# Memory keys and values computed in the cross stage, four gate blocks in the recurrent tail, and compact decay masks, in a two-layer hybrid decoder

**Profile.** One profiled execution on the slowest core, in us unless ns is written; L12 is line 12 of the kernel. 1 busy time (PEld: TensorE's weight loads), 2 busy tenths in 40 slices (PEclk: granted clock), 3 DMA queues, 4 the chain that ended last, 5 costly groups with the idle time before them and its releaser, 6 DMA issues.

```text
span 1902.0 us, 30949 instructions
## 1 busy us (share of the span) xinstructions
PE 1719.9 (90%) x14064; PEld 1242.0 (65%) x14064; DVE 591.3 (31%) x993; ACT 445.9 (23%) x766; POOL 0.2 (0%) x4
## 2 busy tenths in 40 slices
PE   7988999988999998989998678998999999797887
PEld 7577778866999866778887544555555555353443
DVE  2443224724555245331374221201111120112122
ACT  2401333335343230122244311111111111111112
POOL 0000000000000000000000000000000000000000
PEclk9999999988999999999999679998999999898989
DMA  7203223432555321232234349996887968799995
GB/s 314 100 35 133 100 100 117 146 121 100 198 176 192 133 100 42 96 131 108 93 135 174 155 168 416 389 347 250 348 308 301 350 255 349 266 418 398 416 405 236
DMA packets 60967, 409.71 MB, mean 215 GB/s; under 512 B 4368, under 2 KB 4752, under 8 KB 27920
## 3 DMA queue, kind: packets, MB, share of 16 engines
q1 hardware_dynamic: 60528, 406.07, 55.2%
q10 hardware_dynamic: 288, 1.31, 0.2%
HBM read 406.31 MB, written 1.05 MB: 214 GB/s over the span
## 4 chain that ended last, share of the span: by engine, by line
PE 81%; DVE 6%; DMA 4%; issue 4%; ACT 4%; SPq 0%; DVEq 0%; ACTq 0%
PE ps L552 79%; PE ps L573 3%; DMA ring<-stream 2%; DVE arena L1637 2%; DMA pairs_first<-stream 1%; DMA pairs_last<-stream 1%; DVE arena L1634 1%; ACT arena L1379 1%; ACT arena L1322 0%; DVE arena L2023 0%; ACT arena L1389 0%; DVE x L1637 0%; DVE arena L1679 0%; DVE arena L1761 0%; DMA par<-params 0%
## 5 line engine op out<-in xcount | busy, mean ns | idle before, releaser
L552 PE MATMUL ps<-ring,arena 128*64 128x256 f32 (+3 forms) x3504 | 341.7, 382 | 46.6 <-issue 32.9
L1637 DVE TENSOR_TENSOR arena<-arena,ps 128x512 f32<-128x512 f32 (+3 forms) x190 | 110.8, 583 | 750.4 <-ACT arena L1595 607.8
L552 PEld LDWEIGHTS ps<-ring,arena 128*64 128x64 f32 (+1 forms) x3504 | 181.1, 129 | 173.9 <-issue 117.7
L552 PE MATMUL ps<-hT,ring 128*128 128x256 f32 x1216 | 282.7, 390 | 3.0 <-ACT arena L1379 2.5
L552 PEld LDWEIGHTS ps<-hT,ring 128*128 128x128 f32 x1216 | 233.6, 195 | 42.4 <-ACT arena L1379 7.4
L552 PE MATMUL ps<-arena 64*64 64x64 f32 (+7 forms) x2152 | 175.0, 268 | 17.1 <-DVE arena L1637 4.6
L552 PE MATMUL ps<-h_parts,gate_up_w 128*128 128x256 f32 x1440 | 179.8, 285 | 5.3 <-DVE gate_up_w L1637 4.9
L552 PEld LDWEIGHTS ps<-h_parts,gate_up_w 128*128 128x128 f32 x1440 | 177.9, 193 | 8.7 <-issue 6.2
L552 PE MATMUL ps<-pairs_last,arena 128*64 128x256 f32 (+3 forms) x1672 | 158.3, 377 | 16.7 <-issue 15.4
L552 PE MATMUL ps<-pairs_first,arena 128*64 128x256 f32 (+3 forms) x1672 | 159.3, 378 | 12.0 <-issue 10.6
L552 PEld LDWEIGHTS ps<-arena 64*64 64x64 f32 (+4 forms) x2152 | 136.7, 156 | 46.6 <-issue 23.7
(11 more groups left out here) (234 smaller groups left out, 1256.6 us busy)
## 6 DMA issues: line engine op xcount, KB each, us to landing
ring<-stream SPq DMA_DIRECT2D x78, 1536.0 KB, 6.4
ring<-stream SPq DMA_DIRECT2D x44, 2048.0 KB, 11.0
pairs_first<-stream SPq DMA_DIRECT2D x22, 2048.0 KB, 10.9
pairs_last<-stream SPq DMA_DIRECT2D x22, 2048.0 KB, 10.9
ring<-stream SPq DMA_DIRECT2D x44, 1024.0 KB, 7.4
pairs_first<-stream SPq DMA_DIRECT2D x22, 1024.0 KB, 6.8
pairs_last<-stream SPq DMA_DIRECT2D x22, 1024.0 KB, 6.7
con<-consts SPq DMA_DIRECT2D x1, 2299.0 KB, 22.3
```

What stands on the lines that cost most here:

```text
L552: return pe.matmul(o, a, b, start=start, stop=stop, skip_group_check=True)
L1637: return dve.tensor_tensor(o, a, b, op)
```

**Old kernel.**

| what | value |
|---|---|
| measured, median of 3 runs | 1903.0 us (1900.67 to 1904.34) |
| profiled execution: its own time, span | 1903.75 us, 1902.0 us |
| busy: TensorE matmul, its weight load, VectorE, ScalarE | 1719.9, 1242.0, 591.3, 445.9 us |
| mean granted TensorE clock | 0.948 |
| from HBM over the span | 406.31 MB, 214 GB/s |
| rwkv of layer 0, first matmul to last chunk (from the chain) | 68 to 161 us |
| nsa, pool and gla of layer 0 | 177 to 322 us |
| cross of layer 0 with the norm ahead of it | 401 to 446 us |
| expert stage, from the end of cross in layer 1 | 1076 to 1902 us |
| the same norm: from the end of the residual add of the merge's first half to the first transpose | 402.2 to 404.5 us |
| 1220 to 1240 us: TensorE busy, DMA share | 20.00 of 20 us, 0.93 |
| 1700 to 1720 us: TensorE busy, DMA share | 15.97 of 20 us, 1.02 |

**Reference program.**

```python
for l in range(2):
    h = rms_norm(x, norm_mix[l])
    pA, pB, pC, pD = split(h @ w_in[l])
    o = [nsa_mixer(pA), pool_mixer(pB), rwkv7_mixer(pC), gla_mixer(pD)]       # each (256, W)
    x += sum(sigmoid(h @ w_gate[l, i] + b_gate[l, i]) * (o[i] @ w_branch[l, i]) for i in range(4)) @ w_out[l]
    hc, mem_n = rms_norm(x, norm_ca[l]), rms_norm(mem, mem_norm)
    q = hc @ w_ca_q[l]
    k, v = split(mem_n @ w_ca_kv[l])                # memory keys and values, (256, 256) each
    x += softmax(q k^T / 8) v @ w_ca_o[l]           # 4 heads of 64
    x += swiglu(norm(x)) if l == 0 else top2_of_8_experts(norm(x))
# rwkv7 inside: per head a state S (64 x 64); S = S * w - (S kk) b + v k; y = S r
# gla inside: chunks of 16 tokens, 4 heads; new = state * exp(blast) + k_end^T v
```

**Patch.** The keys of the memory go into the norm ahead of cross (first half) and behind the queries (second half), the values behind the scores. Four of the gate blocks, until now in nsa, go into the recurrent tail in their place, so each of the last three attention units of nsa has fewer blocks between its steps; `gate_octet` and `gate_block` renumber them and the weight blocks follow in the stream. The decay products are computed for the two 64-token halves only, into separate banks, and the masks shrink from 256 to 128 columns, with half as many VectorE operations; the products of the chunk loop that read the masked tiles contract over 64 rows instead of 128. The 12 columns of attention gates are transposed out of an input chunk that is computed anyway. The products of gla are put in another order. In the expert stage the first two slots change places, the load of the second pair waits for the memory values, and once per expert a load waits until the next expert has begun.

```diff
-                return (more_first, more_last)[g % SLOTS]
+                return (more_last, more_first)[g % SLOTS]
...
             sp.wait_ge(merged_out, 2 * TT)
-            for g in range(2):
-                gate_up_pair(g)
-                down_pair(g)
+            gate_up_pair(0)
+            down_pair(0)
+            sp.wait_ge(mem_done, 4)
+            gate_up_pair(1)
+            down_pair(1)
             for g in range(2, SLOTS):
                 sp.wait_ge(slab_read, n_slabs - 2 * (SLOTS - 1 - g))
                 gate_up_pair(g)
                 down_pair(g)
             for g in range(SLOTS, N_PAIRS):
+                if (g - SLOTS) % PAIRS == PAIRS - 1:
+                    sp.wait_ge(expert_begun, (g - SLOTS) // PAIRS + 2)
                 sp.wait_ge(pair_done, g - SLOTS + 1)
                 gate_up_pair(g)
...
             def norm(k):
+                if k % 3 == 2:
+                    memory_keys(k // 3, 0)
...
-                for b in range(6):
+                for b in PROJECT_ORDER:
                     if b == 4:
-                        w = slab(FIRST_SLAB[l] + 2)[:, OCT:2 * OCT]
+                        pe.wait_ge(proj_act, 4 * l + 2)
                         for tt in range(TT):
-                            for kc in range(KC):
-                                m = mm(bank(4)[:, tt * 12:(tt + 1) * 12], hT[:, kc, tt * P:(tt + 1) * P],
-                                       w[:, kc * P + MISC_GATES:kc * P + MISC_GATES + 12],
-                                       kc == 0, kc == KC - 1)
+                            m = turn(bank(4)[:, tt * P:(tt + 1) * P], pfm[:, FM_MISC, tt * P:(tt + 1) * P])
                         m.then_inc(proj_done, 1)
                         continue
...
-                    pe.wait_ge(proj_act, 4 * l + 3)
+                    pe.wait_ge(proj_act, 4 * l + 4)
...
-                    if n:
-                        gate(l, 3 + 3 * n)
-                    gate(l, 4 + 3 * n, 1 if n else 0)
+                    gate(l, 8 + 2 * n)
                     turn_probs(u, P * (tt + 1))
-                    gate(l, 5 + 3 * n)
+                    if n < 3:
+                        gate(l, 9 + 2 * n)
...
                 pe.wait_ge(gl_dve, 7 * l + 4)
                 for tt in range(TT):
-                    for h in range(4):
-                        for n in range(8):
+                    for n in range(8):
+                        for h in range(4):
                             m = mm(bank(4 + tt)[32 * h:32 * h + 32, n * HD:(n + 1) * HD],
                                    gl_k8[:, tt, n, 32 * h:32 * h + 32],
                                    ptm[:, tt, TM_GV + h * HD:TM_GV + (h + 1) * HD])
                 pe.wait_ge(gl_dve, 7 * l + 5)
                 for hp in range(2):
                     for tt in range(TT):
+                        o = [bank(6)[h2 * HD:(h2 + 1) * HD, hp * 256 + tt * P:hp * 256 + (tt + 1) * P]
+                             for h2 in range(2)]
                         for h2 in range(2):
                             h = 2 * hp + h2
-                            o = bank(6)[h2 * HD:(h2 + 1) * HD, hp * 256 + tt * P:hp * 256 + (tt + 1) * P]
-                            mm(o, ptm[:, tt, TM_GV + h * HD:TM_GV + (h + 1) * HD], gl_att[:, tt, h, :],
+                            mm(o[h2], ptm[:, tt, TM_GV + h * HD:TM_GV + (h + 1) * HD], gl_att[:, tt, h, :],
                                True, False)
-                            for n in range(8):
-                                m = mm(o[:, n * C_GL:(n + 1) * C_GL], gl_s[:, 8 * tt + n, :],
+                        for n in range(8):
+                            for h2 in range(2):
+                                h = 2 * hp + h2
+                                m = mm(o[h2][:, n * C_GL:(n + 1) * C_GL], gl_s[:, 8 * tt + n, :],
                                        gl_q[:, h, tt * P + n * C_GL:tt * P + (n + 1) * C_GL], False, n == 7)
...
             def memory_keys(l, cc):
                 if cc == 0:
-                    pe.wait_ge(fill_copied, 10 * (l + 1))
+                    pe.wait_ge(x_tile, 5 * l + 1)
                     pe.wait_ge(mem_ready, KC)
-                w = octet(l, O_KV + cc)
+                w = octet(l, O_KEYS[cc])
                 for kc in range(KC):
                     m = mm(bank(4)[:, cc * 256:cc * 256 + 256], w[:, kc * P:(kc + 1) * P], memT[:, kc, :],
                            kc == 0, kc == KC - 1)
                     m.then_inc(mem_done, 1)
 
             def memory_values(l):
+                pe.wait_ge(x_tile, 5 * l + 2)
                 for kc in range(KC):
-                    w = octet(l, O_KV + 2 + kc // 4)[:, (kc % 4) * 256:(kc % 4 + 1) * 256]
+                    w = octet(l, O_VALUES + kc // 4)[:, (kc % 4) * 256:(kc % 4 + 1) * 256]
                     for mt in range(2):
-                        m = mm(bank(5 + mt)[:, 0:256], memT[:, kc, mt * P:(mt + 1) * P], w,
+                        m = mm(bank(6 + mt)[:, 0:256], memT[:, kc, mt * P:(mt + 1) * P], w,
                                kc == 0, kc == KC - 1)
...
-                for tt in range(TT):
-                    for hp in range(2):
-                        kr = rw_kr[:, hp, :, :, tt * P:(tt + 1) * P].rearrange("p a b t -> p (a b) t")
-                        m = mm(bank(2 * tt + hp), rw_bt[:, hp, tt * P:(tt + 1) * P], kr)
-                m.then_inc(rw_pe, 1)
+                for which, keys in ((0, rw_bt), (1, rw_kt)):
+                    for tt in range(TT):
+                        for hp in range(2):
+                            for half in range(2):
+                                tok = slice(tt * P + half * C_RW, tt * P + (half + 1) * C_RW)
+                                o = bank(2 * which + tt)[64 * half:64 * half + 64, hp * 256:(hp + 1) * 256]
+                                kr = rw_kr[:, hp, :, :, tok].rearrange("p a b t -> p (a b) t")
+                                m = mm(o.rearrange("p (a t) -> p a t", a=4), keys[:, hp, tok], kr)
+                    m.then_inc(rw_pe, 1)
                 fill(l, 5)
-                pe.wait_ge(rw_dve, 7 * l + 5)
-                for tt in range(TT):
-                    for hp in range(2):
-                        kr = rw_kr[:, hp, :, :, tt * P:(tt + 1) * P].rearrange("p a b t -> p (a b) t")
-                        m = mm(bank(2 * tt + hp), rw_kt[:, hp, tt * P:(tt + 1) * P], kr)
-                m.then_inc(rw_pe, 1)
-                pe.wait_ge(rw_dve, 7 * l + 6)
+                pe.wait_ge(rw_act, 8 * l + 5)
...
                         mm(o, rw_kr[:, h // 2, h % 2, 0, tok], rw_s[:, ch % 2, h // 2, :], True, False)
-                        m = mm(o, rw_ak[:, tt, h // 2, h % 2, 0, rows], rw_v[:, tt, h * HD:(h + 1) * HD],
+                        m = mm(o, rw_ak[rows, tt, h // 2, h % 2, 0, :], rw_v[rows, tt, h * HD:(h + 1) * HD],
                                False, True)
...
-                    for h in range(4):
-                        o = bank(2)[(h % 2) * HD:(h % 2 + 1) * HD, (h // 2) * 256 + ch * C_RW:
-                                    (h // 2) * 256 + (ch + 1) * C_RW]
-                        mm(o, rw_s[:, ch % 2, h // 2, :], rw_kr[:, h // 2, h % 2, 1, tok], True, False)
-                        mm(o, rw_v[:, tt, h * HD:(h + 1) * HD], rw_ak[:, tt, h // 2, h % 2, 1, rows],
-                           False, False)
-                        m = mm(o, rw_u[:, h * HD:(h + 1) * HD], rw_ab[:, tt, h // 2, h % 2, 1, rows],
-                               False, True)
+                    for hp in range(2):
+                        o = [bank(2)[h2 * HD:(h2 + 1) * HD, hp * 256 + ch * C_RW:hp * 256 + (ch + 1) * C_RW]
+                             for h2 in range(2)]
+                        for h2 in range(2):
+                            mm(o[h2], rw_s[:, ch % 2, hp, :], rw_kr[:, hp, h2, 1, tok], True, False)
+                        for h2 in range(2):
+                            mm(o[h2], rw_v[rows, tt, (2 * hp + h2) * HD:(2 * hp + h2 + 1) * HD],
+                               rw_ak[rows, tt, hp, h2, 1, :], False, False)
+                        for h2 in range(2):
+                            m = mm(o[h2], rw_u[rows, (2 * hp + h2) * HD:(2 * hp + h2 + 1) * HD],
+                                   rw_ab[rows, tt, hp, h2, 1, :], False, True)
                     m.then_inc(seq_pe, 1)
                 pe.wait_ge(rw_act, 8 * l + 7)
                 mm(bank(0), conc("ones"), rw_y.rearrange("p a b -> p (a b)")).then_inc(rw_pe, 1)
-                memory_keys(l, 0)
+                gate(l, 0)
                 pe.wait_ge(rw_dve, 7 * l + 7)
                 mm(bank(1), conc("ones"), rw_y2.rearrange("p a b -> p (a b)")).then_inc(rw_pe, 1)
-                memory_keys(l, 1)
-                memory_values(l)
+                for g in range(1, N_TAIL):
+                    gate(l, g)
 
...
                 m.then_inc(caq_done, 1)
+                memory_keys(l, 1)
                 pe.wait_ge(caq_copied, l + 1)
+                pe.wait_ge(mem_copied, 2 * l + 1)
```

(110 more changed lines are left out.)

**Forecast.** TensorE was taken to bound both layers outside the experts. About 19 us saved per layer, 38 us in all, less 3 us lost in the experts, gave 1868 us, expected between 1850 and 1886 us.

**Outcome.** The kernel now needs 2.7% less time.

| | before | after |
|---|---|---|
| median | 1902.99 us (4 runs) | 1850.48 us (4 runs, 1847.0 to 1858.04) |
| ratio to before, 95% interval | | 0.9731, [0.9697, 0.9765] |
| span of the profiled execution | 1902.0 us | 1851.1 us |
| TensorE matmul busy | 1719.9 us | 1691.1 us |
| mean granted clock | 0.948 | 0.953 |

The change takes 52.5 us off the median and 50.9 us off the profiled span: 41.0 us ahead of the experts, 9.9 us in them. A granted clock of 1.00 is 2.4 GHz and one of 0.50 is 1.2 GHz; a mean between them is a stretch that had both.

A forecast was written before the change was run, and what follows sets the result against it.

The forecast's parts named there:

- The forecast for the two layers: Both layers outside the experts: the terms sum to about 19 us saved per layer, 38 us in all.
- Moving keys and values: Per layer, nsa gains 11 us from losing four blocks, the tail loses 2 us, cross grows by about 6.5 us.
- Narrow gate matmuls: Attention gates, per layer: 16 narrow matmuls of about 4.1 us become two transposes, saving 3 us with the copy waited for.
- Decay products and masks: Per layer: halved decay products save some 3.7 us, four exposed mask operations of 2.50 us hide behind a projection; 6 us.
- gla: Per layer: alternating column groups saves 2 to 4 us on the 64 small products, some 2 us on state products; 5 us.
- Chunk loop: Chunk loop, per layer: a gain of 2.5 us, given as an estimate.
- Experts: Expert stage: 3 us lost; held loads shorten the 10.77 us pause a little, but load-bound last experts start one pair short.
- the forecast's way to 1920 us: Held loads empty the queues 6 us at each of seven expert changes, nsa shows its waits; slower had chance 0.03.

**Why the prediction was right in direction and where its steps missed.**

Forecast were 1868 us, 1850 to 1886; measured were 1850.5 us, at the fast edge. The main cause of the outcome is that TensorE time was taken from stages in which TensorE sets the pace: 41.0 of the 50.9 us of the profiled gain lie ahead of the experts. The kernel before with only the move of keys, values and gate blocks and the exchanged expert slots reached the expert stage 14.8 us earlier. The order of the gla products and the transposed gate columns were worth 24.9 us: so much earlier again came the changed kernel with the wide masks put back, which adds to the move just these two ahead of the experts. By the two traces the gla order has 14.3 us of them (with the old order put back the kernel took 19.7 us more) and the gate columns have 10.6 us. The compact masks with all that belongs to them add 1.3 us. The last digits are worth little, since the chunk loop alone varies by up to 10 us between profiles. In the experts the time fell by 9.9 us, and of this change the hold of one load per expert until the next expert has begun is the part that was shown: with only the hold taken away the kernel took 13.3 us more, and the profiled expert stage took 827.0 us against 825.9 us before the change and 816.0 us with it.

The forecast for the two layers, 38 us against 41.0 us measured, is near in part by luck. The chunk loop missed by 21 us, and nsa, cross, gla and the gate columns each gave more than their term, 21 us together. In the experts the forecast missed by 12.9 us, and this is most of why the time came out at the edge.

Point by point:

- **Moving keys and values (forecast: nsa 11 us less per layer, tail 2 us more, cross 6.5 us more).** Right in kind. nsa lost four blocks of 3.7 us and became 15.3 and 13.3 us shorter, so its remaining fillers still covered its waits; the tail was 1.7 us longer. For cross the gaps named in the forecast leave 6.0 us of the 14.9 us (2.3, 0.7 and 5.9 us off), stated as about 6.5 us; it took only 2.8 and 4.6 us more. It had run at a mean granted clock of 0.77; with the gaps filled it was 0.93 in layer 0 and 0.86 in layer 1. The two pieces of 16 weighing records had taken 3.7 us each at a clock of 0.50; in layer 0 both fell to 2.0 us at 1.00, in layer 1 one of the two did. That the gaps also cost clock was left out of the sum.
- **Narrow gate matmuls (forecast 3 us, measured 6.5 and 4.1 us per layer).** The direct price was about right: the 32 narrow records had taken 3.5 and 3.7 us up to the start of the next block, and the two transposes in their place take 0.2 us. What the sum left out is the clock behind them. In all four projections profiled with the narrow products (both layers of the kernel before and of the kernel with the move alone) the granted clock fell to means of 0.50 to 0.66 just behind them, and the next block of 16 records took 5.0 to 5.2 us up to the start of what followed it; among 144 records in a row after the change such a block takes 3.45 us, at a clock of 1.00. That is 1.5 to 1.8 us more per layer. In layer 0 another 1.2 us lie in the blocks ahead of the narrow ones; their cause wasn't traced.
- **Decay products and masks (forecast 6 us, measured 6.3 and 5.9 us).** Right. The products took 3.67 us in place of two pieces of 3.60 us, and the exposed 2.50 us of masks are hidden behind a projection.
- **gla (forecast 5 us, measured 7.1 us per layer).** Right in kind: 64 small products into alternating groups of 32 rows took 1.99 instead of 5.98 us, the top of the forecast 2 to 4 us, and the state products gave 3.1 us in place of 2.
- **Chunk loop (forecast 2.5 us gained; lost were 7.2 and 8.8 us per layer).** This step failed in sign. The term was an estimate with no row behind it, and it had no price for products over 64 rows standing between products over 128 rows, nor for the clock. In the changed loop the two shapes alternate, and the stretch of 24 products behind each projection took 4.39 instead of 3.20 us at the same clock of 1.00. With the first output grouped by shape it took 3.55 us, with 6 changes of shape instead of 11 it took 3.76 us, and with the wide products back the whole loop took its old time. The Trainium skill, TensorEngine Tiling (Array Packing), section Key Properties, says "Changing tiling mode (not just tile) drains the TensorE"; the runs agree, at 0.13 and 0.14 us for each change that went (0.63 us for five and 0.84 us for six). One profile shows this part by itself: with the hold taken away, layer 0 happened to run its loop at a clock of 1.00 throughout, and its matmul pieces are 39.1 us, 3.9 us above the 35.2 us of before. So of the 16.0 us lost in both layers about 8 us are the alternation and about 8 us the clock: in each of the five profiles with the 64-row products the granted clock fell in the loop of one layer or both (to a mean of 0.76 in a projection of layer 0 of the changed kernel, and 0.63 in one of the kernel with fewer alternations), and the steps of the three profiles without them all had their old length. The gain of 13.2 us ahead of the loop (decay products, masks and inverse) was thus given back in it: the two traces have 16.0 us lost there, and by the run with the wide masks 1.3 us of gain are left in sum. Why the clock falls there is open: it also fell with fewer alternations.
- **Experts (forecast 3 us lost, measured 9.9 us gained).** This step failed. The forecast priced the hold as one pair of weights fewer at the start of the load-bound last experts. But the DMA engines had been short of work behind the pause into expert 5 (share 0.39 in the ten us behind it before the change, 0.79 after), so the held load was made up at no cost: from the start of expert 5 to the end of the span it is 257.3 us before and 258.1 us after. This also answers the forecast's way to 1920 us: the queues did stand empty in pauses (share 0.02), and it cost nothing. And the pause shrank more than "a little", from 10.77 to 6.80 us; the pauses into experts 2 to 5 are 17.8 us in sum, against 24.1 us before the change and 29.2 us with the hold taken away. Where other loads are still under way the hold does nothing: 12.63 and 11.26 us into the last two experts, which are followed by waits of 19.8 and 20.3 us for weights in any case. The Trainium skill, Runtime: NRT & Kernel Launch, section Instruction fetch mechanics, says that a taken branch whose target isn't in the window already fetched "forces a DMA fetch of the target page before execution can continue". The traces fit this: in the pause into expert 5 the queue named instruction moves two packets in 6.80 us with nothing beside them, and without the hold three packets in 10.99 us beside 500 packets of weights.

Only part of the 9.9 us is seen in the pauses. Over all eight of them the changed kernel is 6.0 us below the kernel before; the other 3.9 us lie between the pauses, and weren't traced. Four profiles with the hold have an expert stage of 816.0 to 824.0 us (the one with the first output grouped is left out, as its tokens are routed otherwise), the three without it one of 825.9 to 830.4 us; so the sign is the same in all of them, but the size isn't fixed to better than several us. Where the code lies may add to this: with the move alone the pauses into experts 1 to 4 were 4.2 to 4.5 us without any hold, where the changed kernel without its hold had 4.4 to 9.2 us. This wasn't tried.

**What to carry to other kernels.**

Filler matmuls belong where the gap is not just there but also lets the clock fall; moving them from a stage that keeps enough of them costs nothing there. Order small products so that neighbours go to different output rows, and don't alternate products over 128 rows with products over 64 rows in one stretch: a smaller contraction can be the slower one. Look at the granted clock of what stands behind a piece of odd shape, and not only at the piece. Where an engine branches, keep bulk loads from being issued just ahead of the branch, if the queues will be idle behind it anyway.

**What was not expected of the hardware.**

- The same chunk loop, in the same code, had matmul pieces of 39.1 us in layer 0 of one kernel's profile (clock 1.00) and of 49.8 us in another's (clock 0.75 to 0.81); differences of a few us between kernels with this loop say little.
- Behind 32 records of 12-column products, which took 3.6 to 3.9 us with TensorE shown as busy throughout, the granted clock fell to means of 0.50 to 0.66 in four projections of four, and the next 16 records took 5.0 to 5.2 us. In the six profiles without these products the clock was 1.00 in this place, in both layers.
- The pause at a change of expert went with the number of packets that the queue named instruction moved in it: 2.8 to 5.3 us with one packet, 6.1 to 9.2 us with two, and 10.7 to 16.0 us with three or four, over eight changes in each of eight profiles. With loads of 1.7 to 2.0 MB beside a single packet it took 4.2 to 5.1 us. Whether more packets make the pause longer, or a longer pause holds more of them, wasn't tried.
